# Attention probabilities turned on four row quarters of the array, output products in three parts a cycle

**Profiler page.** One profiled execution on the slowest core, in us unless ns is written; L12 is line 12 of the kernel. 1 busy time (PEld: TensorE's weight loads), 2 busy tenths in 40 slices (PEclk: granted clock), 3 DMA queues, 4 the chain that ended last, 5 costly groups with the idle time before them and its releaser, 6 DMA issues.

```text
span 1071.9 us, 17673 instructions
## 1 busy us (share of the span) xinstructions
PE 1053.1 (98%) x7338; PEld 912.6 (85%) x7338; DVE 459.8 (43%) x944; ACT 353.0 (33%) x722; POOL 157.2 (15%) x160
## 2 busy tenths in 40 slices
PE   9999999999999999999999999999999999999995
PEld 7988889999999999999999887777888888888884
DVE  6545442212122111112112001877777777667654
ACT  6410011111111111111112112455666666666620
POOL 0011112020110000000000000742222222322211
PEclk9999999999999999999999999999999999999998
DMA  9561113222211233333331433765444543344112
GB/s 340 199 184 44 45 40 122 80 79 72 74 61 51 103 120 130 118 130 113 118 111 69 122 124 96 261 207 159 137 135 155 157 136 121 109 128 141 58 70 68
DMA packets 112287, 128.43 MB, mean 120 GB/s; under 512 B 7224, under 2 KB 86224, under 8 KB 112208
## 3 DMA queue, kind: packets, MB, share of 16 engines
q1 hardware_dynamic: 107312, 112.62, 32.6%
q10 hardware_dynamic: 4896, 14.68, 4.3%
HBM read 82.17 MB, written 48.26 MB: 122 GB/s over the span
## 4 chain that ended last, share of the span: by engine, by line
PE 97%; DVE 1%; DMA 1%; issue 0%; POOL 0%; POOLq 0%; ACT 0%; DVEq 0%; ACTq 0%; SPq 0%
PE s_ps L1228 35%; PE s_ps L1245 17%; PE out_ps L1430 16%; PE pt_ps L1228 8%; PE o_ps L1394 6%; PE s_ps L1323 6%; PE pt_ps L1365 3%; PE s_ps L1352 1%; PE s_ps L1430 1%; PE o_ps L1257 1%; PE out_ps L1257 1%; PE o_ps L1408 0%; PE out_ps L1264 0%; PE s_ps L1272 0%; DMA yr<-s_y 0%
## 5 line engine op out<-in xcount | busy, mean ns | idle before, releaser
L1228 PE MATMUL s_ps<-xh,ring 128*128 128x512 f32 (+1 forms) x1200 | 341.2, 362 | 0.8 <-ACT st L834 0.8
L1228 PEld LDWEIGHTS s_ps<-xh,ring 128*128 128x128 f32 x1200 | 221.2, 188 | 24.5 <-issue 1.2
L1228 PE MATMUL s_ps<-xl,ring 128*128 128x512 f32 (+1 forms) x600 | 217.1, 362 | 0.0
L1245 PE MATMUL s_ps<-ring,xh 128*128 128x512 f32 x544 | 169.8, 393 | 0.0
L1228 PEld LDWEIGHTS s_ps<-xl,ring 128*128 128x128 f32 x600 | 112.6, 188 | 11.9
L1245 PEld LDWEIGHTS s_ps<-ring,xh 128*128 128x128 f32 x544 | 100.5, 188 | 20.5 <-issue 0.3
L873 ACT ACTIVATE prob<-prob,low 128x640 f32<-128x640 f32 (+3 forms) x128 | 97.6, 764 | 57.5 <-DVE low L1078 57.5
L1078 DVE CUSTOM_DVE_ANT_1 prob<-s_ps,bias 128x640 f32<-128x640 f32 (+1 forms) x112 | 85.7, 803 | 54.5 <-PE s_ps L1323 54.3
L1430 PE MATMUL out_ps<-wo_h,yh 128*128 128x512 f32 x248 | 101.4, 409 | 4.8 <-DVE yl L1180 4.8
L1245 PE MATMUL s_ps<-ring,xl 128*128 128x512 f32 x272 | 106.0, 390 | 0.0
L1430 PE MATMUL out_ps<-wo_l,yh 128*128 128x512 f32 x248 | 98.3, 396 | 0.0
(11 more groups left out here) (151 smaller groups left out, 1225.1 us busy)
## 6 DMA issues: line engine op xcount, KB each, us to landing
raw<-w_all ACTq DMA_DIRECT2D x26, 512.0 KB, 3.6
r<-x SPq DMA_DIRECT2D x17, 512.0 KB, 3.8
q<-s_q SPq DMA_DIRECT2D x16, 512.0 KB, 4.2
k<-s_k SPq DMA_DIRECT2D x16, 512.0 KB, 6.0
y_out<-r SPq DMA_DIRECT2D x15, 512.0 KB, 2.7
x_raw<-x_t SPq DMA_DIRECT2D x12, 384.0 KB, 12.7
s_mix<-st SPq DMA_DIRECT2D x17, 256.0 KB, 2.3
v_all<-st SPq DMA_DIRECT2D x17, 256.0 KB, 2.0
```

The source lines that it names most:

```text
L1228: last = nc.tensor.matmul(bank[b][:, 0:width], w[:, kc, :], xx[:, kc, :], start=kc == 0 and a == 0, stop=kc == KC - 1 and a == 2)
L1245: last = nc.tensor.matmul(out, xx[:, kc, cols], ring[:, 0:GRP, side, kc, :], start=kc == 0 and a == 0, stop=kc == KC - 1 and a == 2)
```

**Timings so far.**

| | before |
|---|---|
| time, median of 3 | 1074.05 us |
| profiled execution, own time | 1073.99 us |
| its span | 1071.9 us |
| TensorE products busy | 1053.1 us (98%) |
| TensorE weight loads busy | 912.6 us (85%) |
| VectorE / ScalarE / GpSimd busy | 459.8 / 353.0 / 157.2 us |
| chain that ended last | TensorE 97%, VectorE 1%, DMA 1% |
| granted TensorE clock, mean | 0.994 |

**Computes.**

```python
q, k, v_b, z_b, u_a, v_a, z_a = slices of  x @ w_in          # v_a and u_a through gelu, v_a normalised
a_out = u_a * (tril(w_s) @ v_a + b_s)                        # per 128-frame chunk and channel group
...
def _band_attn_prompt(q, k, v, rel_table):                   # 64-frame chunks, own chunk + 8 before
    ...
    scores = jnp.einsum('bnqhd,bnkhd->bnhqk', qc, kb).astype(jnp.float32) * (HEAD_DIM_B ** -0.5) + bias[None, None]
    scores = jnp.where(valid[None, :, None, None, :], scores, -jnp.inf)
    p = jax.nn.softmax(scores, axis=-1).astype(v.dtype)
    o = jnp.einsum('bnhqk,bnkhd->bnqhd', p, vb)
...
def _merge(x, a_out, z_a, b_out, z_b, w_out, g, bb):
    y = jnp.concatenate([a_out * jax.nn.silu(z_a), b_out * jax.nn.silu(z_b)], axis=-1)
    out = jnp.einsum('bse,ed->bsd', y, w_out)
    return _layernorm(ALPHA * x + out, g, bb)
```

**Patch.** Each 128x128 block of probabilities is turned by four transposes of 32 queries (one for each row quarter of the array) in place of two of 64. Quarters 0 and 1 go to the two banks of pt_ps, quarters 2 and 3 to the second banks of the two scores' tensors. ScalarE copies quarters 2 and 3 one by one and then 0 and 1 together: three copies for every unit. Turning a unit waits for the bias sums of the next one, and scores that reach their second bank wait for the copies of quarters 2 and 3. The 24 products of a cycle are done in parts of 6, 9 and 9: between turning and scores, after the scores, and after the second turning. The last value projections get a bank of their own (out_ps), and the order of work on ScalarE and VectorE within a cycle is changed.

```diff
--- before.py
+++ after.py
@@ -72,12 +72,14 @@
 
 def banks():
 
-    place, used, chunk = {}, [0] * NCH, 0
+    place, used, chunk = {}, [0] * (NCH + 1), 0
     for event in EVENTS:
         if event[0] == "chunk":
             b, chunk = chunk % NCH, chunk + 1
+        elif event[0] == "va":
+            b = event[1] % 4
         else:
-            b = event[1] % 4 if event[0] == "va" else 1 + 2 * (event[1] % 2)
+            b = 1 + 2 * (event[1] % 2) if event[1] < V_EARLY else NCH
         place[event] = (b, used[b])
         used[b] += 1
     return place, used
@@ -138,7 +140,7 @@
 
 def turned_copies(u):
 
-    return 3 if key_tiles(UNITS[u][0]) > 4 else 1
+    return 3
 
 
 def before(count):
@@ -149,11 +151,13 @@
 
 
 COPIES_BEFORE = before(turned_copies)
-TURNED_BEFORE = before(lambda u: 4 if key_tiles(UNITS[u][0]) > 4 else 2)
-
-
-
-
+
+
+
+
+
+THIRDS = [(0, 2), (2, 5), (5, 8)]
+QUARTER = 32
 V_CYCLES = TILES - V_EARLY
 CYCLES = V_CYCLES + 2 * TILES
 START = [V_CYCLES + 2 * n for n in range(TILES)]
@@ -301,9 +305,10 @@
         pt_both = ctx.enter_context(nc.psum_tensor("pt_ps", [P, 2, 8, HD], f32))
         o_ps = ctx.enter_context(nc.psum_tensor("o_ps", [P, 512], f32))
         out_ps = ctx.enter_context(nc.psum_tensor("out_ps", [P, 512], f32))
-        fifth_ps = [s_ps[half][:, 640:768] for half in range(2)]
+        pt_flat = pt_both[:].rearrange("p a g t -> p a (g t)")
+        quarter_ps = [pt_flat[:, 0], pt_flat[:, 1], s_ps[0][:, 512:1024], s_ps[1][:, 512:1024]]
         bank = [s_ps[0][:, 0:512], s_ps[0][:, 512:1024], s_ps[1][:, 0:512], s_ps[1][:, 512:1024],
-                pt_both[:, 0].rearrange("p g t -> p (g t)")]
+                pt_both[:, 0].rearrange("p g t -> p (g t)"), out_ps[:]]
         mix_ps = [o_ps, out_ps]
 
 
@@ -328,7 +333,7 @@
         wh_done = sem("wh_done")
         w_ready = sem("w_ready")
         proj_done = sem("proj_done")
-        evac = [sem(f"evac{b}") for b in range(NCH)]
+        evac = [sem(f"evac{b}") for b in range(NCH + 1)]
         handed = sem("handed")
         st_stored = [sem(f"st_stored{s}") for s in range(4)]
         mv_v_ready = sem("mv_v_ready")
@@ -851,18 +856,17 @@
 
                 if not 0 <= unit < NU:
                     return
-                n = key_tiles(UNITS[unit][0])
-                if n > 4:
-                    act.wait_ge(turned, TURNED_BEFORE[unit] + 2)
-                    for half in range(2):
-                        held = pt[unit % 2][:, 8:10, HD * half:HD * half + HD]
-                        nc.scalar.activation(held, fifth_ps[half].rearrange("p (g t) -> p g t", g=2), ACT.Copy).then_inc(pt_copied, 1)
-                act.wait_ge(turned, TURNED_BEFORE[unit + 1])
+                m = 2 * key_tiles(UNITS[unit][0])
+                act.wait_ge(turned, unit + 1)
                 if unit == 1:
                     act.wait_ge(ya_full, GRP * NCH)
-                m = min(8, 2 * n)
-                held = pt[unit % 2][:, 0:m, :].rearrange("p g (h t) -> p h g t", h=2)
-                nc.scalar.activation(held, pt_both[:, :, 0:m, :], ACT.Copy).then_inc(pt_copied, 1)
+                for n in (2, 3):
+                    held = pt[unit % 2][:, 0:m, QUARTER * n:QUARTER * n + QUARTER]
+                    src = quarter_ps[n][:, 0:QUARTER * m].rearrange("p (g t) -> p g t", g=m)
+                    nc.scalar.activation(held, src, ACT.Copy).then_inc(pt_copied, 1)
+                held = pt[unit % 2][:, 0:m, 0:2 * QUARTER].rearrange("p g (n t) -> p n g t", n=2)
+                src = pt_flat[:, :, 0:QUARTER * m].rearrange("p n (g t) -> p n g t", g=m)
+                nc.scalar.activation(held, src, ACT.Copy).then_inc(pt_copied, 1)
 
             def exponent(unit, h):
                 if not 0 <= unit < NU:
@@ -919,18 +923,11 @@
 
             for cycle in range(CYCLES):
                 copy_turned(2 * cycle - 2)
-                for h in range(2):
-                    exponent(2 * cycle, h)
-                if 1 <= cycle < V_CYCLES:
-                    copy_v(V_EARLY + cycle - 1)
                 for n in range(TILES):
                     if START[n] - 1 == cycle:
                         y_high_part(n)
-                for n in range(POOL_TILES):
-                    if START[n] + 2 == cycle:
-                        centre(n)
-                for b in at_cycle(cycle, -1):
-                    place_stream(b)
+                for h in range(2):
+                    exponent(2 * cycle, h)
                 for b in at_cycle(cycle, 2):
                     keep_sums(b)
                 for b in at_cycle(cycle, 1):
@@ -938,10 +935,15 @@
                 copy_turned(2 * cycle - 1)
                 for b in at_cycle(cycle, 0):
                     stream_exponent(b)
+                if cycle < V_CYCLES:
+                    copy_v(V_EARLY + cycle)
+                for n in range(POOL_TILES):
+                    if START[n] + 2 == cycle:
+                        centre(n)
+                for b in at_cycle(cycle, -1):
+                    place_stream(b)
                 for h in range(2):
                     exponent(2 * cycle + 1, h)
-                if cycle == V_CYCLES - 1:
-                    copy_v(V_EARLY + cycle)
 
 
 
@@ -1183,11 +1185,13 @@
             for cycle in range(CYCLES):
                 if closes_tile(2 * cycle - 3):
                     gate(UNITS[2 * cycle - 3][0])
-                biases(2 * cycle)
                 for h in range(2):
                     normalise(2 * cycle - 1, h)
                 for b in at_cycle(cycle, 1):
                     normalise_stream(b)
+                biases(2 * cycle)
+                for b in at_cycle(cycle, 0):
+                    add_stream_bias(b)
                 for h in range(2):
                     normalise(2 * cycle, h)
                 for n in range(TILES):
@@ -1196,8 +1200,6 @@
                 n, h = divmod(cycle - V_CYCLES, 2)
                 if n >= 0:
                     residual(n, h)
-                for b in at_cycle(cycle, 0):
-                    add_stream_bias(b)
                 for b in at_cycle(cycle, 2):
                     gate_stream(b)
                 biases(2 * cycle + 1)
@@ -1235,6 +1237,8 @@
                 c = max(n for n in range(NCH) if CHUNKS[n][0] <= t * P)
                 cols = slice(t * P - CHUNKS[c][0], t * P - CHUNKS[c][0] + P)
                 if k0 == 0:
+                    if kind == "v" and t == V_EARLY:
+                        pe.wait_ge(mixed, TILES)
                     if t == 0:
                         pe.wait_ge(w_ready, (6 if kind == "va" else NGROUPS) - 2)
                     if used:
@@ -1315,7 +1319,7 @@
                         pe.wait_ge(s_copied, 2 * (b + 1))
                 runs = key_runs(t)
                 for first, count, at_c in runs:
-                    if at_c == 512 and has_fifth(unit - 2):
+                    if at_c == 512:
                         pe.wait_ge(pt_copied, COPIES_BEFORE[unit - 2] + 2)
                     for i, (a, c) in enumerate(((0, 0), (0, 1), (1, 0))):
                         for h in range(2):
@@ -1340,32 +1344,21 @@
                 if not 0 <= unit < NU:
                     return
                 t, _ = UNITS[unit]
-                nk = key_tiles(t)
                 pe.wait_ge(normed, 2 * unit + 2)
-                if has_fifth(unit):
-                    pe.wait_ge(biased, min(2 * (unit + 2), 2 * NU))
-                    if has_fifth(unit - 1):
-                        pe.wait_ge(pt_copied, COPIES_BEFORE[unit - 1] + 2)
-                    for h in range(2):
-                        for half in range(2):
-                            rows = slice(HD * half, HD * half + HD)
-                            last = nc.tensor.transpose(fifth_ps[half][:, HD * h:HD * h + HD],
-                                                       prob[slot(unit, h)][rows, 4 * P:5 * P], ident[rows, rows])
-                            if h == 1:
-                                last.then_inc(turned, 1)
+                pe.wait_ge(biased, min(2 * (unit + 2), 2 * NU))
                 if unit == 0:
-                    pe.wait_ge(evac[4], BANK_USED[4])
+                    for b in (1, 3, 4):
+                        pe.wait_ge(evac[b], BANK_USED[b])
                 else:
                     pe.wait_ge(pt_copied, COPIES_BEFORE[unit])
-                lo, blocks = P if t == 2 else 0, min(8, 2 * nk)
-                for i in range(blocks):
+                lo = P if t == 2 else 0
+                for i in range(2 * key_tiles(t)):
                     b, h = i // 2, i % 2
-                    for half in range(2):
-                        rows = slice(HD * half, HD * half + HD)
-                        last = nc.tensor.transpose(pt_both[:, half, i, :], prob[slot(unit, h)][rows, lo + b * P:lo + (b + 1) * P],
-                                                   ident[rows, rows])
-                        if i == blocks - 1:
-                            last.then_inc(turned, 1)
+                    for n in range(4):
```

(24 more changed lines are left out.)

**After the run.** New time over old: 1.0137, so slower.

The changed kernel takes 1088.93 us (median of 4 runs, 1088.61 to 1089.38) where the kernel before, on the same chip, takes 1073.91 us. The ratio is 1.0137, 95% interval 1.0125 to 1.0149: 15 us slower, where 6 us were forecast. The profiled execution after has a span of 1086.6 us at a mean granted clock of 0.997.

A forecast was written before the change was run, and what follows sets the result against it. TensorE was taken to set the time in the last 36 cycles. From 1074 us, less 6 for turning and 3 of idle, plus 13 for array-shape changes and 2 for new waits, gave 1080 us, range 1064 to 1096.

The forecast's parts named there:

- TensorE bounds the stage: Last 36 cycles: TensorE sets the time, with 97% of the chain of waits; DVE and ACT are half idle.
- A change between row-tiled and full-array work costs some 0.1 us: Output work between turning and scores: four more array-shape changes a cycle, 0.1 us each over 32 cycles, adding 13 us.
- one gap of 0.11 us: Leaving row halves for the full array: 0.34 us to the second product against 0.23 us to the next.
- If the moving columns set the pace of the transposes: Turning, 560 groups of four for 560 pairs: 13 us go, or nothing if weight loads set it; about equal weight, 6 us.
- a fixed 20 ns under each group: Turning: a group takes some 42 ns, estimated by halving what lies over a fixed 20 ns of a pair's 65 ns.
- 0.065 us for a pair: Turning before the change: 20 transposes of a five-key-tile unit in 0.65 us, so a pair on row halves takes 65 ns.
- 3 us of idle go: TensorE idle: some 3 us may go, since output work now lies between a unit's turning and its scores.
- 2 us for new waits: Turning waits for biases and scores for copies: 2 us added on TensorE.
- slack, behind six or nine products: New waits of turning for biases and scores for copies have six or nine products, 1.4 or 2.1 us, of slack.

**Why the forecast had the direction and missed the size.**

The main cause of the 15 us is the output and value products put between a unit's turning and its scores. Turning and scores are row-tiled: their products use 32 or 64 of the array's 128 rows each, and several run side by side. The inserted products use the full array. With them in place and the turning put back to halves, the kernel took 1090.44 us against 1074.06 us for the kernel before on the same chip; moving one of the two inserted parts of a cycle behind the scores brought it to 1081.16 us. One insertion is thus 9.3 us over the kernel, and 0.35 to 0.4 us in a cycle without a stream. With no insertion such a cycle took 11.43 us, as before.

Point by point:

- *TensorE bounds the stage, so what it does more of shows in full.* Right: its busy time grew by 15.2 us and the span by 14.7 us, while its waits went from 7.9 to 6.8 us.
- *A change between row-tiled and full-array work costs some 0.1 us; four more in each of 32 cycles cost 13 us.* Right in mechanism, too small in size: one of the two steps that failed. The forecast took one gap of 0.11 us, between the first and second product, as the price of going over to the full array. The timeline has a second one on the same change: 0.16 us from the last transposes to the first product, 0.10 us over the pace. With 0.10 us for the way back, an insertion is 0.31 us by its gaps and 0.35 us by the cycle, not 0.2 us. Both insertions together made the kernel with halves 16.4 us slower (1090.44 less 1074.06), although its waits were 1.7 us shorter (4.8, 0.7 and 0.7 us for 7.9 us), so they cost about 18 us where 13 were forecast (an estimate from these four numbers; it also holds what the granted clock and the new orders did). Cycles with a stream lose less than the 0.7 us of the others, 0.4 to 0.6 us for the two. In eight of them a full-array transpose for the stream stood between the second turning and its scores already, which would explain a part of it; no run separates that. The Trainium skill ("TensorEngine Tiling (Array Packing)", Key Properties) says that a change of tiling mode drains TensorE. The traces agree: products started 0.10 us late on each side of an inserted part, and the weight loads ahead of the scores stood idle 64 times, 22.4 us in all, and 3 times before.
- *If the moving columns set the pace of the transposes, quarters save 13 us, if the weight loads set it, nothing; taken as 6 us.* This is the other step that failed; the quarters saved about 2 us. The 13 us also rested on a fixed 20 ns under each group, which no row shows. The medians differ by 1.5 us (1090.44 with halves, 1088.93 with quarters), and in the traces a cycle is some 0.06 us shorter. The spacing did not move: once a stretch runs, blocks start every 0.063 us with two transposes of 64 queries, with four of 32 and with two of 32. The forecast's 0.065 us for a pair had the slower start of the stretch in it. With only two of the four quarters turned the kernel took 1089.59 us, so it isn't the number of transposes either, nor their issue. What the three kinds share is the load of 128 columns of weights into each row group for every block. That this load sets the pace fits all three. The Trainium skill ("TensorE: Matmul & The Clock Gate", LDWEIGHTS (loading the stationary operand)) says that the time of a weight load goes by its columns and not by its rows; the traces agree, with 137 ns for the transposes' loads on 32 rows, 139 ns on 64 and 138 ns on 128 rows (the stream's), 128 columns each. A fixed time per block for some other reason would look the same here, and no run changed the number of weight columns, so the cause of the pace stays open.
- *3 us of idle go.* Right in size: 3.4 us went. The waits for VectorE's bias sums and probabilities fell from 3.1 to 0.7 us, with the turning on halves too. The wait for the low part of y, the input of the output products, fell from 4.8 to 3.8 us; it stands in the last tile, where no attention is left to cover it.
- *2 us for new waits.* Right in size: 2.3 us came, at the first turning of four early cycles, each 0.10 us behind the bias sums of the next unit. With the turning on halves, which in those cycles does not wait for these sums, there was none. They are not where the forecast had reckoned slack, behind six or nine products, but right behind the scores and the short weighing of v. The copies of the quarters held up nothing, as the forecast had it. Without the inserted parts they held up the scores by about 0.5 us a unit, and the kernel took 1107.94 us.

The sum as measured, with the waits of one profile each: 18.1 us for the insertions, less 2.1 us for the turning (1.5 us, and 0.6 us more of waits than on halves), less 1.1 us of waits, is 14.9 us. The forecast was 13 less 6 less 1, which is 6 us. So 5 of the missing 9 us are the price of an insertion and 4 are the turning; the waits came out as forecast.

Turning in quarters was therefore no gain to pay with. Its two extra banks were the scores' second ones, so scores had to wait for copies, so work had to go in between, and that work broke two stretches of row-tiled products in each cycle.

**What to carry to other kernels.**

Count the changes between row-tiled and full-array work on TensorE, and read their price from both sides, the last old instruction to the first new one and the first new one to the second; here a full-array stretch put inside a row-tiled one cost 0.31 us by its gaps and 0.35 to 0.4 us by the cycle. Splitting a transpose over more row groups gained next to nothing here, since its spacing did not follow the moving columns; a trial with two sizes would have told that before the kernel was built. Read the spacing of a running stretch apart from its start. The filler that hid a wait of some 0.5 us a unit cost 0.35 us itself, as it used the full array between row-tiled neighbours; a filler of their own shape was not tried.

**What the runs showed of the hardware that was not expected.**

Two 32-query transposes a block, on two row quarters, took as long as four on four quarters (1089.59 and 1088.93 us), and a block of two 64-query ones started at the same 0.063 us after the one before it. And waits on TensorE had a second price: in the run that put the 24 value products into one stretch and one bank, with the old orders of ScalarE and VectorE, they waited 1.9 and 2.2 us for that bank, and the granted clock stood at half its full level (1.2 for 2.4 GHz) for 3.4 us twice, within 2 us of the end of the first and of the second wait, with products 0.43 us apart in place of 0.23 us; behind a third wait of 2.2 us it stayed full. In the last tile, where TensorE waits 3.8 us for y in the changed kernel and 4.8 us before, the granted clock fell to half in both, for 3.4 and 6.8 us.
